# The first output block of wo, slot by slot inside the cross attention's last steps

## The edit

The first wo block is collected in bank 7 instead of its bank of the usual turn. The phase becomes a generator that yields after each slot: slot 0 is multiplied in attention step 7 (between the last scores and the transposes of unit 6), slot 1 in step 8 (ahead of the transposes of unit 7), slots 2 and 3 behind the last step, each with a wait for its own head. The split of the fourth slot (with its `mods` chunk on VectorE) moves ahead of the attention. The hunks with `slot(PH["wo"])(0, PRE)` and `ahead=PRE + 1` stand in ScalarE's and in VectorE's program. The two dummy matmuls into bank 7 behind wo's second slot are dropped.

```diff
+        FIRST_BANK = {"wo": 7}
...
-            body(0, True, min(PRE, ph.S))
+            body(0, True, min(ahead, ph.S))
...
-                        b = bank[(ph.block0 + k) % 2]
+                        b = bank[FIRST_BANK.get(ph.name, ph.block0 % 2) if i == 0 and k == 0 else (ph.block0 + k) % 2]
...
                             if extra:
                                 extra(i, j)
+                            yield
...
-            SHIFT_AT = {"glu": ((1, 0),), "wout": ((1, 4), (2, 3)), "memk": ((0, 4),), "wo": ((0, 1),),
+            SHIFT_AT = {"glu": ((1, 0),), "wout": ((1, 4), (2, 3)), "memk": ((0, 4),), 
...
+                if beside and u == len(units) - 1:
+                    beside(0)
                 if 1 <= u <= len(units):
...
                     mm.then_inc(probs_t, 1)
+                if beside and u == len(units):
+                    beside(1)
...
-            attention("cross")
-            act_in(XA_H)
-            phase(PH["wo"], act)
+            wo = steps(PH["wo"], act)
+            def wo_slot(n):
+                c.at(act_ready, n + 1)
+                next(wo)
+            for u in range(XA_H * TT + 2):
+                attention_step("cross", u, wo_slot)
+            wo_slot(2)
+            wo_slot(3)
+            c.end(act_ready, XA_H)
+            for _ in wo:
+                pass
...
+            slot(PH["wo"])(0, PRE)
             attention("cross")
...
-            phase("wo", squared_gained, tail=upper_after("wo"))
+            phase("wo", squared_gained, tail=upper_after("wo"), ahead=PRE + 1)
...
-            residual("wo", tail=lower_after)
+            residual("wo", tail=lower_after, ahead=PRE + 1)
...
+                        if n == 0 and ph.name in FIRST_BANK:
+                            b = FIRST_BANK[ph.name]
```

More of the change, by code:

```diff
@@ L312, in build, with over @@
         block = es.enter_context(nc.Block())
-        def over(ph, slot_of, evac_fn, extra=None, tail=None):
+        def over(ph, slot_of, evac_fn, extra=None, tail=None, ahead=PRE):
             ends = [(k + 1) * ph.slots_per_block - 1 + LAG for k in range(ph.K)]
@@ L448, in phase, with steps @@
             def phase(ph, src, c0=0, after=None, extra=None):
+                for _ in steps(ph, src, c0, after, extra):
+                    pass
+            def steps(ph, src, c0=0, after=None, extra=None):
                 def body(i):
                     for k in range(ph.K):
-                        b = bank[(ph.block0 + k) % 2]
+                        b = bank[FIRST_BANK.get(ph.name, ph.block0 % 2) if i == 0 and k == 0 else (ph.block0 + k) % 2]
                         pe.wait_ge(block_free, i * ph.K + (ph.block0 + k + 1))
@@ L483, in body @@
                                 extra(i, j)
+                            yield
                 for i in range(ph.iters):
-                    body(i)
+                    yield from body(i)
             def mod_matmuls(ph, i):
@@ L728, in _, with attention_step @@
             phase_in("wq")
-            def attention_step(kind, u):
+            def attention_step(kind, u, beside=None):
                 units = attention_units(kind)
@@ L1031, in squared, with phase @@
                 return f
-            def phase(name, evac, extra=None, tail=None):
-                over(PH[name], slot, evac(PH[name]), extra, tail)
+            def phase(name, evac, extra=None, tail=None, ahead=PRE):
+                over(PH[name], slot, evac(PH[name]), extra, tail, ahead)
             def upper_after(name):
@@ L1618, in gated, with phase @@
                 return make
-            def phase(name, evac, extra=None, tail=None):
+            def phase(name, evac, extra=None, tail=None, ahead=PRE):
                 ph = PH[name]
-                over(ph, slot, evac(ph), extra, tail)
+                over(ph, slot, evac(ph), extra, tail, ahead)
             def lower_after(q):
@@ L1635, in add_spare, with residual @@
                 chain(ve.tensor_tensor(o, o, spare[:, 2 * k:2 * k + 2, :], ALU.add))
-            def residual(name, gate=None, extra=None, tail=None, rooted=False, twice=False):
+            def residual(name, gate=None, extra=None, tail=None, rooted=False, twice=False, ahead=PRE):
                 ph = PH[name]
@@ L1642, in residual @@
                     chain(ve.memset(stat[:, 0, :], 0.0))
-                phase(name, resid(gate, True, rooted, twice), extra, tail)
+                phase(name, resid(gate, True, rooted, twice), extra, tail, ahead)
                 c.at(res_sq, ph.nblocks)
```

## The computation

```python
def memory_cross_attention(hn, mem_n, w_q, w_k, w_v, w_o):
    q = (hn @ w_q).reshape(B, T, XA_HEADS, XA_HEAD_DIM)      # 4 heads of 512, T = 256
    k = (mem_n @ w_k).reshape(B, M, XA_HEADS, XA_HEAD_DIM)   # M = 256
    v = (mem_n @ w_v).reshape(B, M, XA_HEADS, XA_HEAD_DIM)
    s = jnp.einsum("bthd,bmhd->bhtm", q, k) * (XA_HEAD_DIM ** -0.5)
    p = jax.nn.softmax(s, axis=-1)
    o = jnp.einsum("bhtm,bmhd->bthd", p, v).reshape(B, T, D_MODEL)
    return o @ w_o
...
h = h + memory_cross_attention(...)
h = h + squared_relu_mlp(rms_norm(h, norm_mlp_g[i]), mlp_w1[i], mlp_w2[i])
```

## Where the time went without the edit

| what | value |
|---|---|
| time, median of 3 runs | 2948.3 us (2948.24 to 2948.65) |
| span of the profiled execution | 2947.0 us |
| PE busy / DVE busy / ACT busy over the span | 96% / 71% / 46% |
| cross attention, first scores to last head's product | 875.17 to 912.43 us |
| wo, first matmul | 914.93 us |
| 901 to 912 us (attention's last steps): PE / DVE / ACT busy of 11.00 us | 7.37 / 2.87 / 2.85 us |
| 959 to 970 us (in wo): PE / DVE / ACT busy of 11.00 us | 11.00 / 10.56 / 5.47 us |
| 981 to 992 us (in wo): PE / DVE / ACT busy of 11.00 us | 10.58 / 10.57 / 4.00 us |
| granted clock in all three stretches | 1.00 |

### Profiler output for the unedited kernel

How to read it: one execution, slowest core, us unless ns; L and a number is a source line. 1 busy time by engine, 2 the same in 40 slices (tenths; PEclk the granted TensorE clock), 3 DMA queues, 4 the chain that set the end, 5 groups by cost and what they waited for, 6 DMA issues and landing times.

```text
span 2947.0 us, 55364 instructions
## 1 busy us (share of the span) xinstructions
PE 2843.1 (96%) x23916; PEld 2794.7 (95%) x23916; DVE 2081.7 (71%) x2901; ACT 1348.1 (46%) x1699; POOL 5.1 (0%) x13
## 2 busy tenths in 40 slices
PE   8999788999999999999999999999989999999998
PEld 8999788999998999999999999988689999999998
DVE  6988654698886878787687877545457665665665
ACT  4445323444443544444544545445445444544453
POOL 0000000000000000000000000000000000000000
PEclk9999899999999999999999999999999999999999
DMA  6555102577773777777787775534155665566553
GB/s 226 187 172 167 63 1 82 172 268 268 271 265 129 266 296 283 269 287 284 274 300 271 264 251 191 179 122 151 57 173 172 199 195 186 194 200 195 189 190 122
DMA packets 160451, 591.58 MB, mean 201 GB/s; under 512 B 17840, under 2 KB 17840, under 8 KB 159696
## 3 DMA queue, kind: packets, MB, share of 16 engines
q1 hardware_dynamic: 159264, 579.93, 56.8%
q0 software_dynamic: 944, 8.12, 0.7%
HBM read 585.88 MB, written 2.10 MB: 200 GB/s over the span
## 4 chain that ended last, share of the span: by engine, by line
PE 91%; DVE 6%; ACT 2%; issue 1%; DMA 1%; POOL 0%; DVEq 0%; ACTq 0%; POOLq 0%
PE bank L474 80%; DVE wlo L1523 2%; PE bank L510 1%; PE bank L774 1%; PE bank L493 1%; PE bank L669 1%; PE bank L514 1%; PE bank L667 1%; PE bank L661 1%; PE bank L746 1%; PE bank L754 0%; DVE modacc L1509 0%; PE bank L745 0%; ACT whi L952 0%; PE bank L502 0%
## 5 line engine op out<-in xcount | busy, mean ns | idle before, releaser
L474 PE MATMUL bank<-act,whi 128*128 128x256 f32 x10144 | 1761.9, 279 | 39.2 <-DVE wlo L1523 18.4
L474 PEld LDWEIGHTS bank<-act,whi 128*128 128x128 f32 x10144 | 1544.6, 189 | 43.6 <-issue 16.3
L1523 DVE TENSOR_TENSOR wlo<-raw,whi 128x1024 fp32r<-128x1024 f32 x906 | 1096.2, 1221 | 467.0 <-ACT whi L952 450.4
L474 PE MATMUL bank<-act,wlo 128*128 128x256 f32 x5072 | 1411.5, 278 | 0.0
L952 ACT ACTIVATE whi<-raw 128x1024 fp32r<-128x1024 f32 x906 | 943.7, 1057 | 799.4 <-PE bank L474 798.7
L474 PEld LDWEIGHTS bank<-act,wlo 128*128 128x128 f32 x5072 | 961.3, 190 | 0.0
L474 PE MATMUL bank<-hid,whi 128*128 128x256 f32 x3456 | 590.4, 276 | 1.3 <-DVE wlo L1523 1.3
L474 PEld LDWEIGHTS bank<-hid,whi 128*128 128x128 f32 x3456 | 520.9, 188 | 1.7 <-DVE wlo L1523 1.1
L474 PE MATMUL bank<-hid,wlo 128*128 128x256 f32 x1728 | 477.5, 276 | 0.0
L1509 DVE SCALAR_TENSOR_TENSOR modacc<-modraw,small,modacc 128x512 f32<-128x512 f32 x480 | 348.0, 745 | 15.9 <-DMA modraw<-mods 11.3
L474 PEld LDWEIGHTS bank<-hid,wlo 128*128 128x128 f32 x1728 | 324.7, 188 | 0.0
(11 more groups left out here) (322 smaller groups left out, 1582.5 us busy)
## 6 DMA issues: line engine op xcount, KB each, us to landing
raw<-stream SPq DMA_DIRECT2D x906, 512.0 KB, 4.6
modraw<-mods SPq DMA_DIRECT2D x192, 512.0 KB, 4.5
h<-x_t SPq DMA_DIRECT2D x4, 512.0 KB, 5.5
memV<-mem_t POOLq DMA_DIRECT2D x1, 2048.0 KB, 9.0
tmp<-ctx_t POOLq DMA_DIRECT2D x1, 2048.0 KB, 11.0
out_t<-tmp SPq DMA_DIRECT2D x4, 512.0 KB, 2.7
cz<-catt POOLq DMA_DIRECT2D x1, 1216.0 KB, 12.7
bias<-na_bias POOLq DMA_DIRECT2D x1, 1024.0 KB, 5.1
```

What stands on the lines that cost most here:

```text
L474: mm = pe.matmul(b[:, hf * T:(hf + 1) * T], lhs, rhs, start=(kc == 0 and hf == 0 and n == 0), stop=(kc == ph.chunks - 1 and n == 2), skip_ ...
L1523: ve.tensor_tensor(wlo[:, at % SPL_N, :], raw[:, at % RAW_N, :], whi[:, at % SPL_N, :].bitcast(F32), ALU.subtract).then_inc(split_done, 1)
```

## Expected

It took TensorE to count over the whole span, with VectorE's splits limiting wo. Wo's end moves about 0.8 us: 2948.3 - 0.8 = 2947.5 us; predicted 2947.4 us, range 2945.6 to 2948.8 us.

## Timing with the edit

About level: a run takes 0.14% less time than it did.

The changed kernel takes 2943.85 us (median of 20 runs, 2941.92 to 2952.18), the kernel before 2948.53 us in the same comparison (20 runs, 2945.94 to 2953.20). The ratio is 0.9986, 95% interval 0.998 to 0.9992: a gain of 4.7 us by the medians and of 2.4 to 5.9 us by the interval. The prediction said 2947.4 us, a gain of about 0.8 to 0.9 us.

A forecast was written before the change was run, and what follows sets the result against it.

The forecast's parts named there:

- VectorE bounds wo, and TensorE's head start is mostly lost: In wo: TensorE reaches slot 4 6 us earlier, then stalls on VectorE's splits; wo's end moves only about 0.8 us.
- Of VectorE's idle time around its first addition, 0.42 and 0.34 us are TensorE's doing, the 1.13 us behind the addition is ScalarE's: At wo's start on VectorE: only 0.42 and 0.34 us come from TensorE; 1.13 us is ScalarE's in-order work and stays.
- The fourth split and its chunk leave wo's start, 2.6 us: At wo's start on VectorE: the fourth split moves away, minus 2.6 us.
- The last head comes 2.5 us later: At attention's end: slots 0 and 1 add 5.6 us, fill waits of 1.0 and 2.7 us, delaying the product about 2.5 us.

## Review

### Why the prediction's mechanism held and its sum did not

The main cause: behind the first block of wo it is VectorE that sets the pace (splits, mods chunks, additions), and the change gains what it takes off VectorE's path. From the attention's first scores to the end of wo's tail on VectorE, where the residual's fourth normed lower part is made, 3.06 us are gained, while TensorE finishes wo's first block 7.9 us earlier. VectorE's part from the last head's lower part to its first addition onto h got 3.54 us shorter, and the last head's lower part came 0.44 us later. Behind that addition VectorE's seven idle stretches in wo are the same with and without the change, from 0.40 to 1.92 us, and none is ended by TensorE. With one of the two mods instructions of each chunk left out in wo the same change gains 7.06 us on the same distance. So 4 us of TensorE's head start are taken back by VectorE's load; why the last 0.9 us of the 7.9 do not come either is open.

- **VectorE bounds wo, and TensorE's head start is mostly lost: right.** The prediction had TensorE early by 6 us (measured 7.9) and stalling on the splits of slots 7 and 8, where it waits 0.69 and 1.06 us. In all it waits for splits six times in wo, 4.0 us by the idle times of its rows (0.19, 0.69, 1.06, 0.69, 0.97, 0.39), where it waited once, 0.39 us, before.
- **Of VectorE's idle time around its first addition, 0.42 and 0.34 us are TensorE's doing, the 1.13 us behind the addition is ScalarE's: right.** The first two are gone, the third is 1.13 us again. With a shorter wait that the rows show without a bracket, 1.08 us of waits went instead of 0.76.
- **The fourth split and its chunk leave wo's start, 2.6 us: right, but only with the other half.** With this split ahead of the attention and nothing else changed, VectorE got a wait of 2.25 us for a buffer that TensorE had not used yet, and the timed ratio was 0.9992 (0.9983 to 1.0002). With the early slots on TensorE and this split left behind the attention, TensorE waited 2.99 us for it, and the ratio was 0.9999 (0.9989 to 1.0008). With both halves, the chunk and the split left VectorE's path with 2.46 us, their distance from start to start. The four buffers of split slots tie the two engines; each half alone opens a wait on the other one.
- **The last head comes 2.5 us later: the step that failed.** It came 0.44 us later. This term was to eat the 2.6 us nearly whole; with 0.4 in its place the prediction's own sum is 2.6 - 0.4 + 0.8 = 3.0 us, against the 3.06 measured. Two things that the runs show made it too large:
  - The table load ahead of the first exponential. Before, its 1.28 us stood behind the first maximum, on the chain that leads to the first probabilities and so to all later ones. The change puts a copy on ScalarE between a wait and the exponential, and the load then runs ahead of the maximum. With that wait put back behind the copy the distance grew by 1.16 us. The prediction had no term for the load.
  - The place of slot 1, read wrongly from the diff. It stands behind the last transposes; with slot 1 ahead of them, as the prediction had it, the distance grew by 0.51 us, as the last head's product then waits for the copy of the last probabilities.

  Together with the 0.44 us these make 2.1 us. The other 0.4 us of the 2.5 are open: the terms that the prediction names for this step, two slots of 5.6 us in all into waits of 1.0 and 2.7 us, leave 1.9 us and not 2.5, and it does not say where the rest comes from. So the term was too large by its own working too.

The Trainium skill, page "ScalarE: Activation LUTs", section "What ACT_TABLE_LOAD costs", gives a load of about 1283 ns and, with a drain, about 2.66 us for a switch of sets. The load's row agrees, 1.28 us. With the load behind the maximum, the exponential starts 1.30 us behind the load's start, and the distance grew by 1.16 us; no run shows a drain on this path, and the measurement decides.

The time measured moved by 4.7 us, the traces' distance by 3.1. The interval of 2.4 to 5.9 us holds 3.1, and the rest is within what the executions differ by ahead of the attention (first scores between 871.78 and 877.52 us in eight traces of eight kernels, with the same work of TensorE up to there). That they differ is measured; that it explains the 1.6 us is argued.

### What to carry to other kernels

When one engine gets work out of another's idle time, ask first which engine bounds the next stage: the gain is what leaves that engine's path, not the idle time that was filled. Where buffers tie two engines, moving work on one alone turns into a wait on the other; both halves are worth making together even if neither pays alone. And look at what stands between a wait and the first use of a new function on ScalarE: one instruction there took the table load off the path here, worth 1.16 us.

### What was not expected of the hardware

With only the fourth split moved ahead, the last head's 16 matmuls took 5.38 us instead of 3.69, at a granted clock of 0.79 in the 8 us around them, behind 2.71 us of idle TensorE; the kernel before had the same idle time there and kept 1.00. With only TensorE's slots moved and the fourth split left behind the attention, TensorE waited 2.99 us and the clock was 0.73 in the 4 us around and behind this wait and 0.85 in the next 4; VectorE had no wait there, so nothing was lost on its path.

The same stands at w1's start in five of the eight traces, those of the kernel before and of the changed kernel among them: behind a wait of 2.27 to 2.48 us, the clock is 0.83 in the ten microseconds from 140 us behind the first scores on, and the steps between matmuls double from 0.11 to 0.21 us, which is the lower of the two levels, 1.2 against 2.4 GHz. It is 1.00 in the two kernels with less VectorE work, where this wait is missing, and also in the kernel with only the split ahead, where the wait was 2.47 us. So in these traces the lower clock stood behind idle stretches of 2.3 to 3.0 us, but not behind each of them. What decides was not isolated.
